# Rotary key columns of a latent attention as a small fp32 tile, and two memory key tiles ahead of a factor

**Profiler page.** The page is one execution under the profiler, slowest core; times in us unless marked ns, Lnnn a source line. Parts: engine busy times, 40 slices in busy tenths (PEclk is TensorE's granted clock), DMA queues, the critical chain, the costliest instruction groups (busy, mean ns, idle before and its releaser), DMA issues.

```text
span 2351.5 us, 28579 instructions
## 1 busy us (share of the span) xinstructions
PE 2292.1 (97%) x10844; PEld 1626.3 (69%) x10844; DVE 1357.1 (58%) x2347; ACT 918.9 (39%) x1600; POOL 216.6 (9%) x176
## 2 busy tenths in 40 slices
PE   7999999999999999999999999999999999999998
PEld 6754876444675478744458788888888778888886
DVE  5786654323668755433347757777435665877722
ACT  4486542211338744321133234444223233444421
POOL 2202201000220211100000011000001002000000
PEclk9999999999999999999999999999999999999999
DMA  5300439999530024799974323333333423333331
GB/s 175 92 1 19 127 147 383 410 410 410 224 85 19 19 90 179 313 398 409 410 300 140 88 90 92 97 99 99 99 98 135 111 74 94 99 98 93 105 96 48
DMA packets 111447, 380.58 MB, mean 162 GB/s; under 512 B 16336, under 2 KB 17104, under 8 KB 111056
## 3 DMA queue, kind: packets, MB, share of 16 engines
q1 hardware_dynamic: 107568, 365.75, 44.2%
q0 software_dynamic: 2304, 8.39, 0.9%
q10 hardware_dynamic: 1440, 4.62, 0.5%
HBM read 363.51 MB, written 6.29 MB: 157 GB/s over the span
## 4 chain that ended last, share of the span: by engine, by line
PE 86%; DVE 7%; ACT 3%; DMA 2%; POOL 1%; issue 1%; SPq 0%; POOLq 0%; DVEq 0%; ACTq 0%
PE ps L1343 11%; PE ps L1344 11%; PE ps L1345 11%; PE ps L1637 9%; PE ps L1367 5%; PE ps L1369 5%; PE ps L1368 5%; PE ps L1659 5%; PE ps L1526 3%; PE ps L1387 3%; PE ps L1386 3%; PE ps L1388 3%; PE ps L1480 2%; PE ps L1488 2%; PE ps L1669 1%; PE ps L1670 1%
## 5 line engine op out<-in xcount | busy, mean ns | idle before, releaser
L2446 DVE TENSOR_TENSOR wlo<-stage,whi 128x1024 fp32r<-128x1024 f32 x262 | 329.5, 1261 | 294.7 <-ACT whi L1776 294.1
L1343 PE MATMUL ps<-hTh,whi 128*128 128x512 f32 x1120 | 442.7, 395 | 0.0
L1345 PE MATMUL ps<-hTh,wlo 128*128 128x512 f32 x1120 | 437.5, 391 | 0.0
L1344 PE MATMUL ps<-hTl,whi 128*128 128x512 f32 x1120 | 437.2, 390 | 0.0
L1776 ACT ACTIVATE whi<-stage 128x1024 fp32r<-128x1024 f32 x262 | 275.9, 1057 | 328.6 <-PE ps L1369 120.7
L1343 PEld LDWEIGHTS ps<-hTh,whi 128*128 128x128 f32 x1120 | 211.3, 189 | 48.5 <-issue 4.7
L1345 PEld LDWEIGHTS ps<-hTh,wlo 128*128 128x128 f32 x1120 | 210.9, 188 | 44.6
L1344 PEld LDWEIGHTS ps<-hTl,whi 128*128 128x128 f32 x1120 | 211.3, 189 | 42.5
L2350 DVE TENSOR_TENSOR ps<-ps,Rs 128x512 f32<-128x512 f32 x124 | 86.1, 699 | 139.9 <-PE ps L1345 125.9
L2353 DVE SCALAR_TENSOR_TENSOR t<-ps,vecs,t 128x511 f32<-128x511 f32 (+1 forms) x176 | 131.1, 745 | 3.8 <-ACT t L1739 0.7
L2350 DVE TENSOR_TENSOR x<-x,ps 128x512 f32<-128x512 f32 x184 | 116.5, 681 | 28.4 <-PE ps L1369 18.0
(11 more groups left out here) (377 smaller groups left out, 4290.3 us busy)
## 6 DMA issues: line engine op xcount, KB each, us to landing
stage<-in_wpk SPq DMA_DIRECT2D x268, 512.0 KB, 3.6
wa<-in_wd SPq DMA_DIRECT2D x56, 512.0 KB, 15.4
wa<-in_wu SPq DMA_DIRECT2D x54, 512.0 KB, 15.1
wa<-in_wg SPq DMA_DIRECT2D x46, 512.0 KB, 15.2
ws<-in_wg SPq DMA_DIRECT2D x26, 512.0 KB, 13.1
ws<-in_wu SPq DMA_DIRECT2D x24, 512.0 KB, 10.2
wr<-in_wg SPq DMA_DIRECT2D x24, 512.0 KB, 15.6
stage<-in_wd SPq DMA_DIRECT2D x22, 512.0 KB, 16.1
```

Of the source, the lines that this page charges most:

```text
L1343: pe.matmul(o, h, ah, start=k == 0, stop=False)
L1344: pe.matmul(o, h, al, start=False, stop=False)
L1345: t = pe.matmul(o, lo, ah, start=False, stop=k == 7)
L2446: ve.tensor_tensor(M.wlo[i % NW][:, :], M.stage[i % NSTAGE][:, :], f(M.whi[i % NW][:, :]), ALU.subtract).then_inc(*S.wlo.mark(("w", i)))
```

**Timings so far.**

| What | Value |
|---|---|
| time, median of 3 | 2354.87 us (2353.45 to 2355.27) |
| the profiled execution's own time | 2353.28 us |
| its span | 2351.5 us |
| TensorE busy (PE) | 2292.1 us, 97% |
| VectorE busy (DVE) | 1357.1 us, 58% |
| ScalarE busy (ACT) | 918.9 us, 39% |
| GpSimd busy (POOL) | 216.6 us, 9% |
| chain that ended last | PE 86%, DVE 7%, ACT 3%, DMA 2% |
| granted TensorE clock, mean | 0.991 |
| projection matmuls L1343 to L1345 | 1120 of each, 390 to 395 ns each by the profile, overlapping |
| VectorE pass over 128 x 512 (L2350) | 681 to 699 ns |
| ScalarE pass over 128 x 512 (L1739) | 597 ns |
| TensorE's wait for GpSimd ahead of the memory turn (L1332) | 1.2 us in 2 times |

**Reference program.**

```python
def parallel_mixer(h, w_in, ...):                 # h = rms_norm(x, ln_mix[l])
    proj = h @ w_in
    q_g, k_g, v_g, q_lat, kv_lat = jnp.split(proj, IN_OFFSETS, axis=-1)
    ...
    c_q = rms_norm(q_lat, mla_q_norm)             # 256 columns
    q_m = (c_q @ w_q_b).reshape(B, S, MLA_HEADS, MLA_QK_DIM)
    ...
    c_kv = rms_norm(kv_lat[..., :MLA_KV_RANK], mla_kv_norm)      # 128 columns
    k_rope = apply_rope(kv_lat[..., MLA_KV_RANK:].reshape(B, S, 1, MLA_ROPE_DIM), cos_m, sin_m)   # 32 columns

def memory_cross_attention(h, m, w_mem_q, w_mem_kv, w_mem_o):   # h = rms_norm(x, ln_mem[l])
    q = (h @ w_mem_q).reshape(B, S, MEM_HEADS, MEM_HEAD_DIM)
    kv = (m @ w_mem_kv).reshape(B, M, 2, MEM_HEADS, MEM_HEAD_DIM)
    ...
```

**Patch.** The rotary key tile is taken as 64 columns (the 32 and their swapped halves) in fp32, from the raw residual `x`: VectorE multiplies the norm's gain into these weights in one pass, and there is no split into high and low parts for the chunk. Eight matmuls write two column groups, even feature blocks to partitions 0 to 63 and odd ones to 64 to 127; ScalarE copies one group out, VectorE adds the other and does the rotation. The step moves from ahead of the latent query's sums to between the sums and the turn of the factor. In the memory stage the third and the fourth key tile both stand between the norm's sums and the turn of its factor.

```diff
--- before.py
+++ after.py
@@ -86,6 +86,7 @@
 POS = {kind: {p: i for i, p in enumerate(seq)} for kind, seq in SEQ.items()}
 
 ROUTE = (37, 75)
+KCOLS = (3, 41)
 OSQ = {4: 0, 0: 1, 1: 2, 2: 3, 3: 2, 5: 3, 6: 2, 7: 3}
 OSQ_PAST = {3: 1, 5: 2, 6: 3, 7: 5}
 OSQ_ADD = {1: 0, 2: 0, 3: 0, 5: 4, 6: 4}
@@ -165,6 +166,10 @@
         while self.loaded <= i:
             self.load()
         self.split += 1
+        if i in KCOLS:
+            self.do("wkcols", KCOLS.index(i), i)
+            self.load()
+            return True
         self.do("whi", i)
         if self.held is None:
             self.do("wlo", i)
@@ -419,10 +424,13 @@
 
         proj("c0")
         proj("c1")
-        i, u = self.fm(s, ns)
         lat("cq", ("c0", "c1"))
         proj("ckv")
         self.tick()
+        i, u = self.chunk(), self.take()
+        self.do("kcols", l, i, u)
+        self.rel.add(i)
+        self.do("rs", ns, i, u, 128)
         lat("ck", ("ckv",))
         self.do("krope", l, u, i)
         self.drop(u)
@@ -520,8 +528,10 @@
             self.drop(u)
         key(0)
         key(1)
-        self.scale(ns, lambda: key(2))
-        key(3)
+        def keys():
+            key(2)
+            key(3)
+        self.scale(ns, keys)
 
         def vout(m, u, i):
             self.do("mem_v", l, m, u, i)
@@ -1054,6 +1064,7 @@
         self.whi = [at(f"whi{i}", OWH + 4 * KB * i, [128, 1024], F32R) for i in range(NW)]
         self.wlo = [at(f"wlo{i}", OWL + 4 * KB * i, [128, 1024], F32R) for i in range(NW)]
 
+        self.wkc = [at(f"wkc{i}", OWL + 4 * KB * i, [128, 512]) for i in range(NW)]
         self.wrt = [at(f"wrt{i}", OWL + 4 * KB * i, [128, 256]) for i in range(NW)]
         self.qs = [A(f"qs{i}", (16 + 2 * i if i < 4 else 2 * i) * KB, [128, 512], F32R) for i in range(8)]
         self.kh = [A(f"kh{i}", (4, 24)[i] * KB, [128, 512], F32R) for i in range(2)]
@@ -1343,6 +1354,15 @@
                 pe.matmul(o, h, ah, start=k == 0, stop=False)
                 pe.matmul(o, h, al, start=False, stop=False)
                 t = pe.matmul(o, lo, ah, start=False, stop=k == 7)
+            t.then_inc(*S.pe.mark(("w", i), ("fm", i)))
+        elif name == "kcols":
+            l, i, u = a
+            o = claim(u)
+            q.wait_ge(*S.wlo.at("w", i))
+            for k in range(8):
+                q.wait_ge(*(S.dve if l or k % 2 == 0 else S.act).at("x", 3 * l, k))
+                g = 64 * (k % 2)
+                t = pe.matmul(o[g:g + 64, :], M.wkc[i % NW][:, 64 * k:64 * k + 64], M.x[:, k, :], start=k < 2, stop=k > 5)
             t.then_inc(*S.pe.mark(("w", i), ("fm", i)))
         elif name == "route":
             l, i, u = a
@@ -1774,7 +1794,7 @@
             if i in (38, 76):
                 q.wait_ge(*S.pe.at("e", i // 38 - 1, 177))
             ac.activation(M.whi[i % NW][:, :], M.stage[i % NSTAGE][:, :], ACT.Copy).then_inc(*S.whi.mark(("w", i)))
-        elif name == "wroute":
+        elif name in ("wroute", "wkcols"):
             S.whi.point("w", a[1])
         elif name == "whi_half":
             l, i, h = a
@@ -1819,7 +1839,9 @@
                 hi = (M.cqh if t == "cq" else M.ckh)[:, i, :]
                 copy(hi, M.tmp[i][:, :], ("hi", (t, l), i))
         elif name == "krope":
-            l = a[0]
+            l, u, i = a
+            q.wait_ge(*S.dve.at("rs", i))
+            copy(M.tmp[2][64:128, :], M.ps[u[0]][0:64, :], ("kcols", l), ("free",) + u)
             q.wait_ge(*S.dve.at("krope", l))
             copy(M.krope[96:128, :], M.krope[64:96, :], ("krope", l))
         elif name == "head_hi":
@@ -2445,6 +2467,15 @@
                 q.wait_ge(*S.pe.at("e", i // 38 - 1, 177))
             ve.tensor_tensor(M.wlo[i % NW][:, :], M.stage[i % NSTAGE][:, :], f(M.whi[i % NW][:, :]),
                              ALU.subtract).then_inc(*S.wlo.mark(("w", i)))
+        elif name == "wkcols":
+            l, i = a
+            q.wait_ge(*S.stage[i % NSTAGE].at("load", i))
+            q.wait_ge(*S.pe.at("w", i - NW))
+            c = l * NV1 + V1["ln_mix"][0]
+            ve.tensor_tensor(M.wkc[i % NW][:, :].rearrange("p (k e) -> p k e", k=8),
+                             M.stage[i % NSTAGE][:, :].rearrange("p (k e) -> p k e", k=8)[:, :, 0:64],
+                             M.vecs[:, c:c + 8].unsqueeze(2).to_broadcast([128, 8, 64]),
+                             ALU.mult).then_inc(*S.wlo.mark(("w", i)))
         elif name == "wroute":
             l, i = a
             q.wait_ge(*S.stage[i % NSTAGE].at("load", i))
@@ -2535,8 +2566,12 @@
             l, u, i = a
             q.wait_ge(*S.dve.at("rs", i))
             q.wait_ge(*S.rope.at("rope", l))
-            tt(M.tmp[2][64:96, :], M.ps[u[0]][96:128, :], M.mcs[96:128, :], ALU.mult)
-            tt(M.krope[64:96, :], M.ps[u[0]][64:96, :], M.mcs[64:96, :], ALU.mult, ("free",) + u)
+            q.wait_ge(*S.act.at("kcols", l))
+            tt(M.tmp[2][64:128, :], M.tmp[2][64:128, :], M.ps[u[0]][64:128, :], ALU.add, ("free",) + u)
+            after_own()
+            tt(M.krope[64:96, :], M.tmp[2][64:96, :], M.mcs[64:96, :], ALU.mult)
+            after_own()
+            tt(M.tmp[2][64:96, :], M.tmp[2][96:128, :], M.mcs[96:128, :], ALU.mult)
             after_own()
             tt(M.krope[64:96, :], M.krope[64:96, :], M.tmp[2][64:96, :], ALU.add, ("krope", l))
         elif name == "head_norm":
```

**Effect.** Run time stayed within half a per cent, up by 0.32%.

| What | Before | After |
|---|---|---|
| time, median of 9 runs each, side by side | 2353.45 us (2351.35 to 2355.45) | 2360.61 us (2359.01 to 2365.06) |
| ratio, 95% interval | | 1.0032 (1.0024 to 1.0041) |
| the profiled execution | 2353.28 us, span 2351.5 us | 2363.74 us, span 2361.8 us |
| TensorE busy | 2292.1 us | 2295.6 us |
| granted TensorE clock, mean | 0.991 | 0.987 |

The kernel became slower by 0.32% (7.2 us between the medians), and its time lies above the range of the prediction. TensorE has 16 instruction records fewer and is busy longer. The profiled execution after is one of the longer ones, and its span grew by 10.3 us.

What follows compares the result with a forecast made beforehand. TensorE sets the pace through projections, a four-engine chain of small steps around the latent query's factor. 2 x 1.3 + 1.2 less about 2.4 given back is 1.4 us gained: 2353.5 us, range 2348.8 to 2357.5.

Steps and rivals of the forecast that it cites:

- the time from the squares to the latent factor's turn: Latent query's factor: sums to 639.5, new tile to 641.3 in the second layer; turn about 1.3 us earlier.
- stand idle for the squares: TensorE ahead of the latent query's sums: idle from 633.9 to 637.62 in the second layer, 3.7 us.
- given back for the clock: Sums and new tile take twice their time at half clock, in one layer or both: 1 to 3 us lost.
- the price of the fp32 tile: Rotary key tile: eight fp32 matmuls at 0.22 us, 1.8 us against 5.5, so 3.7 us less TensorE work per layer.
- VectorE behind the tile: One more pass (0.68 us) and a ScalarE copy (0.6 us); key factor's power near 651, TensorE there near 652.5.
- the half clock of before: Second layer before the change: clock 0.50 of full after the latent factor's turn until 649.1, where the next projection begins.
- The memory tiles: Memory stage: the two key tiles remove a wait of 1.2 us in both layers together.
- a way to slower: Clock at 0.50 from idle time through key tile, both layers, plus VectorE's longer chain: 3 us each, 2360 us; slower 0.12.

**Why the prediction was wrong.**

The forecast was no change, 2353.5 us; measured were 2360.61 us beside 2353.45. The main cause is the new place of the rotary key tile. Around it stands a chain: ScalarE squares the two latent query tiles, TensorE sums the squares in one-column matmuls, VectorE and GpSimd make a factor of the sums, and TensorE turns it ("the latent factor's turn"). The key factor is the same for the latent key, one projection tile (k) later. Times below are counted from "the norm's turn", TensorE's last step ahead of all this.

- **The order was the cause, as the runs show in both directions.** With the small fp32 tile put back ahead of the latent query's sums, and all else of the change left, the kernel took 2351.29 us, 0.9990 of the time before (0.9980 to 0.9999), where the whole change has 1.0032. With the old tile of 24 matmuls moved to the new place and nothing else changed, it took 2362.64 us, 1.0035. The old tile covered the time in which VectorE and ScalarE scale, copy and square the two latent query tiles. Behind the norm's turn TensorE now waits some 2.5 and 0.6 us for these squares in each layer, and the gap that the tile fills at its new place was 1.35 us.

- **The step that failed: the time from the squares to the latent factor's turn.** The forecast had seen that TensorE would stand idle for the squares (3.7 us; measured 3.1 us) and that the clock could fall there; both happened, in both layers. But it put the sums and the new tile at 3.6 us at full clock, with 1 to 3 us given back for the clock in both layers together, so that the turn would come 1.3 us earlier in each layer at full clock. They took 8.1 us in the first layer (39.02 to 47.14 us) and 8.5 us in the second (641.91 to 650.44 us), and the turn came 3.1 and 3.6 us later (9.10 us behind the norm's turn before; 12.23 and 12.65 us after). At full clock they would have taken about 5.2 us: 14 sums 1.65 us, as with TensorE kept busy ahead of them, and the tile 3.6 us, as at its old place. So some 1.6 us of the miss in each layer are the price of the tile (next point), and 2.9 and 3.3 us are the half clock: 6.2 us in all where about 2.4 were given.

- **A term mis-sized: the price of the fp32 tile.** 32 records of the trace in 7.09 us were read as 32 matmuls of 0.22 us. Each fp32 matmul of the program stands in the trace as two records: the experts' step that was read has 16, and the new tile's eight are listed as 16. At full clock the tile took 3.65 us, not 1.8, so it saves 1.9 us of TensorE work in a layer and not 3.7. At its new place, partly at half clock, it took 5.0 and 5.9 us, about as much as the old tile's 5.5. At the old place the 1.9 us came to 0.04 us at the key factor in the first layer and 0.9 us in the second, since there the latent factor waits 2.02 us for GpSimd instead of 1.35 and the clock falls about there as before.

- **How much of the clock could be taken back.** With matmuls of the identity in the idle time the kernel took 2356.41 us, 1.0015 of the time before instead of 1.0032: about half of the loss. The sums then ran at full clock, and the fall moved into the tile; what makes the clock fall there stays open. Stretches of the traces are at 0.50 or 1.00 (1.2 or 2.4 GHz) or a mixture, and of the nine runs after the change the four longest (2362.67 to 2365.06 us) had a mean granted clock of 0.986 to 0.989, the other five (2359.01 to 2360.61 us) 0.990 to 0.992. The Trainium skill, "TensorE: Matmul & The Clock Gate", section "Part 1: The HAM clock gate", says that the clock has two levels, and that the number of matmuls that run at the lower one at a kernel's start differs between runs of one kernel. The traces agree on the two levels; the spread that they show is that of the whole execution, not of its start.

- **A chain that was seen and judged too short: VectorE behind the tile.** The forecast had the key factor's power ready before TensorE comes to it. After the change TensorE waits for it 2.8 us in each layer. The tile ends later by the steps above, and from its end to the latent factors lie 4.4 us of one ScalarE copy and five VectorE passes. Moving the rotation behind the latent factors took that wait away and gained nothing (2361.91 us, 1.0036): the next tile's squares were late instead.

- **Given back: the k tile.** Before the change it started at half clock in both layers; now it runs at full clock, which is 1.3 us less in the first layer and 1.7 in the second (it took 6.98 and 7.47 us before, 5.7 us after). The forecast had read the half clock of before as ending where the next projection begins; it ended inside the k tile, which starts at 645.11 us in the second layer. In that layer of the profiled execution 2.9 us were lost again where the clock fell at the key factor's wait.

- **The memory tiles: right.** Forecast 1.2 us for both layers, read from the two traces 0.9 us in each. The wait ahead of the factor is gone. No run took this part alone.

- **The sum.** From the norm's turn to the attention's first scores the mixer grew by 4.6 us in the first layer and 6.2 us in the second (75.43 to 80.02, 77.14 to 83.35 us). Less 1.7 us of memory that is 9.1 of the 10.3 us by which the profiled span grew; the rest is spread over later stages and was not followed up. The forecast also named a way to slower, at a chance of 0.12: half the clock in both layers through the key tile, and VectorE's longer chain, 3 us in a layer and 2360 us. It had the right causes, on traces that already showed the clock fall behind a shorter gap in both layers. That its number is so close is in part luck: the k tile kept the full clock, and the dearer tile was not in it.

**What to carry to other kernels.**

Before a tile is moved into a wait, ask which wait it covered where it stood: here a 1.35 us gap was filled and one of 3.1 us was opened, and the clock fell there. Moving one in-order piece of a chain over four engines need not shorten it: here the wait only went from the key factor to the next tile's squares, so the chain must be followed to the next place where TensorE meets it. And a price per matmul is read with the count of the program beside the count of the records.

**What the runs showed of the hardware.**

- An fp32 matmul of 128 x 64 weights on 512 columns stands in the trace as two records; eight of them in two column groups took 3.65 us at full clock, 0.46 us each, against 0.23 us from start to start for a 128 x 128 fp32r matmul on 512 columns. Twelve fp32 matmuls of the identity, 128 x 128 weights on 128 columns, were 24 records in 2.84 us, 0.24 us each. Scaled to 512 columns that would be 0.95 us, an estimate from this figure, so a pair of matmuls in two column groups took about the time of one of full width.
- With TensorE kept busy by identity matmuls ahead of them, the one-column sums ran at clock 1.00 (39.0 to 41.6 us), and the dense fp32 tile behind them began with the clock mostly at half (0.60 over 41.6 to 44.0 us): filling the idle time moved the fall from the sums to the tile behind them.
